# Squares on GpSimd and high parts on ScalarE in the output projections of two cross attentions

### What is the reference?

```python
def rmsnorm(x, g):
    xf = x.astype(jnp.float32)
    y = xf * lax.rsqrt(jnp.mean(xf * xf, axis=-1, keepdims=True) + EPS)
    return (y * g.astype(jnp.float32)).astype(x.dtype)

def reference(...):
    for l in range(DEPTH):
        ...
        x = x + cross_attn(rmsnorm(x, norm_cross[l]), rmsnorm(mem, norm_mem[l]), ...)  # ends in "o @ wo", 512 -> 2048
        x = x + conv_ffn(rmsnorm(x, norm_ffn[l]), ffn_in_w[l], ...)
```

### Which lines change?

Both output projections (`xo0`, `xo1`) join the stages whose squares GpSimd adds up (`POOLED`): GpSimd sums the squares of the first seven groups into `sacc`, and TensorE multiplies only that sum and the squares of the last group by ones. ScalarE waits for each updated group, writes its two high parts of `h` with the gain as a scale column, then squares; VectorE waits for the high parts before it writes the low ones.

```diff
-POOLED = ("mix0", "ffn0", "mix1")
+POOLED = ("mix0", "xo0", "ffn0", "mix1", "xo1")
...
-        sq_added = sem("square_added")
+        sq_added, xo_hi = sem("square_added"), sem("xo_h_hi")
...
             load_mem(1, range(1, 4))
+            add_squares("xo0")
             add_squares("ffn0")
...
             add_squares("mix1")
+            add_squares("xo1")
...
                     split(XO[layer] + g + AHEAD)
                     if layer == 0 and g == 0:
                         mem_side(1, 16)
+                    act.wait_ge(group_evac, GROUP[XO[layer]] + g + 1)
+                    for b in range(2):
+                        last = nc.scalar.activation(h[:, 2 * g + b, 0, :], xT[:, 2 * g + b, :], ACT.Copy,
+                                                    scale=pcol("norm_ffn", KT * layer + 2 * g + b))
+                    last.then_inc(xo_hi, 1)
                     residual(S_PHASE[f"xo{layer}"], XO[layer], g, 1)
...
                     split(XO[layer] + g + AHEAD)
-                    residual(GROUP[XO[layer]] + g, g, XO[layer] + g, "norm_ffn", KT * layer)
+                    residual(GROUP[XO[layer]] + g, g, XO[layer] + g, None, None)
+                    dve.wait_ge(xo_hi, 8 * layer + g + 1)
+                    for b in range(2):
+                        last = v.scalar_tensor_tensor(h[:, 2 * g + b, 1, :], xT[:, 2 * g + b, :], pcol("norm_ffn", KT * layer + 2 * g + b),
+                                                      h[:, 2 * g + b, 0, :].bitcast(F32), ALU.mult, ALU.subtract)
+                    last.then_inc(h_ready, 1)
```

More of the change, by code:

```diff
@@ L559, in _ @@
                     r = PCOL[name]
-                    for h in range(2):
-                        act.dma_start(prow[r % P:r % P + 1, r // P, 64 * h:64 * h + 64], v).then_inc(p_loaded, 16)
+                    for half in range(2):
+                        act.dma_start(prow[r % P:r % P + 1, r // P, 64 * half:64 * half + 64], v).then_inc(p_loaded, 16)
                     continue
```

### What does the profiler show before the change?

One profiled execution on the slowest core, in us unless ns is written; L12 is line 12 of the kernel. 1 busy time (PEld: TensorE's weight loads), 2 busy tenths in 40 slices (PEclk: granted clock), 3 DMA queues, 4 the chain that ended last, 5 costly groups with the idle time before them and its releaser, 6 DMA issues.

```text
span 2716.8 us, 46553 instructions
## 1 busy us (share of the span) xinstructions
PE 2614.5 (96%) x18400; PEld 2425.6 (89%) x18400; DVE 1773.5 (65%) x2504; ACT 1130.4 (42%) x1470; POOL 38.4 (1%) x36
## 2 busy tenths in 40 slices
PE   6898998999999999999999999999999999999999
PEld 5798898899898899889988988899888998899889
DVE  4666667666677764776477766776677647764774
ACT  2333444344344443444344445444344434443443
POOL 0000000001000000000000100000000000000000
PEclk8999999999999999999999999999899999999999
DMA  5343433345445565555555543345355555565564
GB/s 154 93 121 106 119 107 110 124 151 182 143 147 186 185 193 181 184 185 189 184 185 185 180 150 111 108 139 166 106 186 185 187 181 184 185 188 184 181 189 149
DMA packets 429635, 432.64 MB, mean 159 GB/s; under 512 B 15487, under 2 KB 427796, under 8 KB 429108
## 3 DMA queue, kind: packets, MB, share of 16 engines
q1 hardware_dynamic: 422832, 422.63, 50.2%
q0 software_dynamic: 1584, 5.40, 0.7%
q10 hardware_dynamic: 5076, 2.56, 0.3%
HBM read 428.44 MB, written 2.10 MB: 158 GB/s over the span
## 4 chain that ended last, share of the span: by engine, by line
PE 85%; DVE 8%; ACT 4%; issue 2%; DMA 1%; POOL 0%; POOLq 0%; SPq 0%; ACTq 0%; DVEq 0%
PE stream L1589 24%; PE stream L1574 13%; PE stream L1575 13%; PE stream L1576 13%; PE stream L1590 12%; PE bank L1680 1%; DVE w_lo L948 1%; ACT scores L882 1%; PE bank L1558 1%; ACT w_hi L527 1%; PE stream L1680 1%; DMA cst<-in_consts 1%; DMA stage<-in_mem 1%; PE bank L1621 1%; DVE k_buf L1002 0%
## 5 line engine op out<-in xcount | busy, mean ns | idle before, releaser
L948 DVE TENSOR_TENSOR w_lo<-w_raw,w_hi 128x1024 fp32r<-128x1024 f32 x800 | 964.4, 1222 | 556.8 <-ACT w_hi L527 554.2
L527 ACT CAST w_hi<-w_raw 128x1024 fp32r<-128x1024 f32 x800 | 835.7, 1048 | 826.6 <-PE stream L1576 472.4
L1589 PE MATMUL stream<-h,w_hi 128*128 128x512 f32 x2816 | 995.6, 399 | 0.0
L1590 PE MATMUL stream<-h,w_lo 128*128 128x256 f32 x2816 | 790.9, 281 | 0.0
L1589 PEld LDWEIGHTS stream<-h,w_hi 128*128 128x128 f32 x2816 | 529.2, 188 | 131.9
L1574 PE MATMUL stream<-act,w_hi 128*128 128x256 f32 x2016 | 575.5, 285 | 1.0 <-DVE act L975 1.0
L1576 PE MATMUL stream<-act,w_lo 128*128 128x256 f32 x2016 | 571.5, 283 | 0.0
L1575 PE MATMUL stream<-act,w_hi 128*128 128x256 f32 x2016 | 571.4, 283 | 0.0
L1590 PEld LDWEIGHTS stream<-h,w_lo 128*128 128x128 f32 x2816 | 531.9, 189 | 0.1
L1574 PE MATMUL stream<-h,w_hi 128*128 128x256 f32 x1536 | 460.6, 300 | 3.0 <-DVE w_lo L948 3.0
L1575 PE MATMUL stream<-h,w_hi 128*128 128x256 f32 x1536 | 439.9, 286 | 0.0
(11 more groups left out here) (370 smaller groups left out, 1739.1 us busy)
## 6 DMA issues: line engine op xcount, KB each, us to landing
w_raw<-in_ffn_in_w SPq DMA_DIRECT2D x352, 512.0 KB, 4.5
w_raw<-in_ffn_out_w SPq DMA_DIRECT2D x176, 512.0 KB, 3.9
w_raw<-in_hyb_in_w SPq DMA_DIRECT2D x96, 512.0 KB, 3.7
w_raw<-in_swa_in_w SPq DMA_DIRECT2D x48, 512.0 KB, 3.6
w_raw<-in_xkv_w SPq DMA_DIRECT2D x32, 512.0 KB, 3.5
w_raw<-in_hyb_out_w SPq DMA_DIRECT2D x32, 512.0 KB, 4.4
w_raw<-in_swa_out_w SPq DMA_DIRECT2D x32, 512.0 KB, 3.5
w_raw<-in_xq_w SPq DMA_DIRECT2D x16, 512.0 KB, 3.7
```

The source lines that it names most:

```text
L527: nc.scalar.copy(whi[:, k], raw[:, n % NRAW]).then_inc(hi_split, 1)
L948: v.tensor_tensor(wlo[:, k], raw[:, n % NRAW], whi[:, k].bitcast(F32), ALU.subtract).then_inc(lo_split, 1)
L1589: mm(bank[:, m, :], whi[:, k, kk, w], h[:, kt, :, :], start=(q == 0 and kk == 0), stop=False, skip_group_check=True)
L1590: last = mm(bank[:, m, 0:TOK], wlo[:, k, kk, w], h[:, kt, 0, :], start=False, stop=(q == 3 and kk == len(kts) - 1), skip_group_check=True)
```

### What were the times without the change?

| what | value |
|---|---|
| time, median of 3 runs | 2713.2 us (2708.11 to 2718.07) |
| the profiled execution: time, span | 2718.92 us, 2716.8 us |
| TensorE matmul busy | 2614.5 us (96%) |
| VectorE busy | 1773.5 us (65%) |
| ScalarE busy | 1130.4 us (42%) |
| GpSimd busy | 38.4 us (1%) |
| mean granted clock of TensorE | 0.986 of full speed |

### What happened to the run time?

The edit cost 0.74% of the run time.

The changed kernel takes 2734.09 us (median of 4 runs, 2731.06 to 2737.23) against 2714.98 us for the kernel before beside it: the ratio is 1.0074, 95% interval 1.0055 to 1.0094, or some 19 us slower. The profiled execution took 2731.06 us, span 2729.1 us, granted clock 0.984.

A forecast was written before the change was run, and what follows sets the result against it. It took a ring of ScalarE and VectorE to pace both output projections; turns of 4.14 us in place of 3.46 cost 4.4 us in layer 1, 8.6 us with layer 0, giving 2722 us, range 2714 to 2730.

The forecast's parts named there:

- The ring sets the pace, and TensorE's and VectorE's relief buys nothing: Output projections: ScalarE and VectorE pace the groups at 3.46 us a turn; TensorE's some 6 us less per layer only waits.
- VectorE had the time of its high parts to spare before: Output projections: the 0.62 us of high parts per group taken off VectorE was spare time, so VectorE would now wait.
- The high parts lengthen a turn by 0.68 us: Between residual and square on ScalarE: two overlapped passes of 0.42 us delay what follows, turn 3.46 to 4.14 us.
- GpSimd's adds, 1.58 us each, fit beside a turn: Output projections: GpSimd's adds of squares, 1.58 us each, run beside a turn; no cost was counted for them.
- The MLP starts later by the ring's delay and by nothing else: Start of layer 1's MLP: 4.4 us later, from first square and seven turns; the TensorE-bound MLP gives nothing back.
- the clock was named as a risk: Longer idle stretches of TensorE with a lower clock behind them would push toward slower; no size or chance of its own.
- forecast 4.4 us: Layer 1's sum, taken as the same for layer 0: first square 0.68 us later, seven turns 29.0 us for 25.31.

### Why was the prediction right in its direction and too small in its size?

The forecast was 2722 us (2714 to 2730), some 9 us slower; the change measured 2734.09 us against 2714.98, 19 us slower.

The main cause is a ring of ScalarE and VectorE through the eight groups of each of the two projections. ScalarE casts a weight piece, VectorE takes its low part and then adds the residual, and only then can ScalarE go on; the change put two more passes of ScalarE into that ring. One turn of it grew from 3.46 us to 4.27 us without an add of GpSimd in it and to 4.71 us with one. From the first to the last square a layer's projection took 32.4 us in place of 25.4 us, 14.0 us for both layers of the 19 to 21 us lost; the high parts alone lost 8.8 us there, so that some 5 us are the adds'. That it is the order and not the load was shown by a kernel with the high parts alone on ScalarE: with the next weight cast behind them it took 2726.04 us (before: 2712.47), with the cast moved ahead of them 2713.07 us (before: 2713.41).

Point by point:

- *The ring sets the pace, and TensorE's and VectorE's relief buys nothing.* Right: TensorE lost 11 us of work over the kernel and waited, and VectorE waited 0.98 and 0.57 us a turn for ScalarE. Giving TensorE work back, in idle passes through the groups, left the time at 2733.36 us.
- *VectorE had the time of its high parts to spare before.* Hardly: in the first three turns of layer 1 its own passes followed each other without a wait and filled the same 3.46 us as the ring, and later, where TensorE set turns of 3.74 us, it waited only 0.18 us. This did no harm to the sum, but it is why adds that slow VectorE cost time even with the high parts left where they were.
- *The high parts lengthen a turn by 0.68 us.* Mis-sized: 0.81 us. The price came from another pass of ScalarE, of 0.42 us; the two high parts took 0.91 us together, and the square started 0.82 us after them. The missing 0.13 us cost about 1 us per layer. The Trainium skill ("VectorE: DVE Perf Modes", the section on the TRN2 errata) gives a ScalarE pass from SBUF 224 cycles beside its columns at 1.2 GHz, by an estimate from it (224 + 256) / 1.2 = 400 ns a pass, 0.80 us for two; the trace agrees, with 0.82 us from the start of the high parts to the square.
- *GpSimd's adds, 1.58 us each, fit beside a turn.* This step failed. They fit in time, but VectorE is slower beside them: the low part of a weight piece took 1.64 to 1.68 us beside an add and 1.23 us without, and that pass is in the ring. Six turns of 0.43 us are 2.6 us per layer. With adds of 16 columns in place of 512, which leaves most of the sum out, the pass was back at 1.23 us, the turn at 4.26 us, and the kernel at 2727.64 us (before: 2712.47). With the adds alone and the high parts left on VectorE the kernel took 2726.27 us (before: 2712.47): there they fell on the low parts of `h`, 1.93 us in place of 0.88. The trace before already had that price, 1.93 us beside each of its 18 adds. The Trainium skill ("SBUF — State Buffer", section "Who interferes with whom") says that a VectorE instruction with two SBUF inputs contends with a GpSimd instruction that reads SBUF; the trace agrees so far as both slowed passes read two operands in SBUF, and no run here has a VectorE pass with only one of them in SBUF beside an add.
- *The MLP starts later by the ring's delay and by nothing else; the clock was named as a risk and given no price.* This step failed too. At the end of each projection TensorE waited 4.57 us for GpSimd's last sum, the granted clock fell to 0.50 (1.2 GHz), and the last sums and the start of the MLP ran slowly, which cost 2.66 us in layer 0 (0.93 + 1.73) and 2.35 us in layer 1 (0.93 + 1.42). With TensorE kept busy in that wait, the turns unchanged, the two stretches were 5.4 us shorter and the kernel took 2727.11 us (before: 2713.41).

Added up for layer 0: forecast 4.4 us; 0.14 us more ahead of the first square, 3.4 us more for the longer turns (0.13 us in seven, 0.43 us in six), 2.7 us at the end, less 0.25 us because its seven turns had taken 25.56 us before and not the 25.31 us of layer 1 that the sum used: about 10.3 us, as measured. Both layers lose 20.6 us by the rows, 19 us by the medians, not 8.6.

### What carries over to other kernels?

Before a pass is moved to an idle engine, find the ring that sets the pace and see whether the pass lands inside it: ScalarE was 42% busy, and two passes placed behind its wait and ahead of the next cast cost 13.6 us, while the same passes with that cast moved ahead of the wait cost nothing that the medians show. Do the same for the engine that is relieved: VectorE was 65% busy over the kernel, and yet waited no more than 0.2 us at a time in most turns of these projections. An add on GpSimd has to be priced by what VectorE does beside it, from a row in which the two overlap: one was in the kernel's own mixer stage. And where TensorE is made lighter without shortening what it waits for, look at the wait in front of the next long stage and at the clock behind it.

### What did the hardware show that was not expected?

- A pair of VectorE passes of 0.88 us took 1.93 us beside a GpSimd add of 1.5 us, and a pass of 1.23 us took 1.66 us when an add covered about its first 0.6 us. This is a part of why the two halves of the change do not add up: with the high parts on ScalarE, VectorE is waiting during part of the add, and the turns lose 14.0 us together where the halves alone lose 8.1 and 8.8 us. The other part is the end of the projections, where each half alone loses time at the lower clock (4.8 us for the adds, 3.0 us for the high parts) and both together 5.0 us.
- The granted clock fell with the wait of 4.57 us before the sums were done, and with a wait of 3.12 us only behind the last sum, inside the MLP: those sums still took 1.13 us, and the matmuls behind them 0.63 us in place of 0.40. In the kernel with the high parts alone and the cast first TensorE waited 1.57 us there, in the one filled at the end 1.02 and 0.72 us, and in both the sums took 1.13 us and the matmuls behind them 0.40 us.
